# Reordering expert weight refills, the second token pair and the residual scaling in a streamed mixture-of-experts block

**Trace summary.** The page is one execution under the profiler, slowest core; times in us unless marked ns, Lnnn a source line. Parts: engine busy times, 40 slices in busy tenths (PEclk is TensorE's granted clock), DMA queues, the critical chain, the costliest instruction groups (busy, mean ns, idle before and its releaser), DMA issues.

```text
span 582.2 us, 8056 instructions
## 1 busy us (share of the span) xinstructions
PE 509.5 (88%) x3068; PEld 337.8 (58%) x3068; DVE 247.1 (42%) x466; ACT 184.8 (32%) x377; POOL 149.3 (26%) x129
## 2 busy tenths in 40 slices
PE   4999999999999996799844889999997887888894
PEld 3888766776676664588643545555554444445431
DVE  3300266796666654400652446333332230225266
ACT  3212255545554454212412122232221220221222
POOL 3444355364231311044001113122211111120100
PEclk9999999999999997799975899999999798899998
DMA  6523221952121125169995778999999999999673
GB/s 231 168 76 106 83 62 40 379 107 66 37 63 47 37 74 204 49 232 340 392 388 199 258 283 294 417 417 417 414 414 418 417 415 416 416 414 418 262 288 144
DMA packets 53239, 144.12 MB, mean 248 GB/s; under 512 B 11014, under 2 KB 27414, under 8 KB 45008
## 3 DMA queue, kind: packets, MB, share of 16 engines
q1 hardware_dynamic: 48160, 134.40, 60.4%
q0 software_dynamic: 5040, 9.18, 4.5%
HBM read 135.45 MB, written 16.27 MB: 261 GB/s over the span
## 4 chain that ended last, share of the span: by engine, by line
PE 38%; DMA 11%; DVE 4%; issue 3%; SPq 1%; ACT 0%; POOLq 0%; DVEq 0%
PE bank L1449 15%; DMA gate_w<-in_w_gate 9%; PE bank L1476 7%; PE bank L1436 2%; PE bank L1243 2%; DMA xe<-h_rows,idx_all 2%; PE bank L1244 2%; PE bank L1245 2%; PE bank L1559 1%; PE bank L1391 1%; PE bank L1571 1%; PE bank L1462 1%; PE bank L1451 1%; DVE hx L922 1%; PE bank L1568 1%
## 5 line engine op out<-in xcount | busy, mean ns | idle before, releaser
L1449 PE MATMUL bank<-gate_w,xeT 128*64 128x256 f32 x512 | 128.6, 409 | 22.3 <-issue 18.8
L1451 PE MATMUL bank<-up_w,xeT 128*64 128x256 f32 x512 | 128.8, 409 | 0.0
L496 POOL TENSOR_TENSOR w_lo<-raw,w_hi 128x1024 fp32r<-128x1024 f32 x32 | 80.5, 2515 | 130.9 <-ACT w_hi L610 130.9
L1449 PEld LDWEIGHTS bank<-gate_w,xeT 128*64 128x64 f32 x512 | 73.0, 148 | 59.1 <-issue 31.9
L1451 PEld LDWEIGHTS bank<-up_w,xeT 128*64 128x64 f32 x512 | 73.0, 147 | 0.0
L1063 DVE TENSOR_TENSOR silu_hid<-silu_hid,bank 64x256 f32<-64x256 f32 x32 | 13.5, 423 | 121.1 <-ACT silu_hid L744 121.0
L1476 PE MATMUL bank<-down_w,hidT 128*64 128x512 f32 x256 | 61.4, 599 | 1.8 <-issue 1.3
L744 ACT ACTIVATE silu_hid<-bank 64x256 f32<-64x256 f32 x32 | 12.0, 375 | 135.5 <-PE bank L1451 135.5
L1243 PE MATMUL bank<-xT_hi,w_hi 128*128 128x512 f32 x128 | 53.6, 418 | 0.8 <-ACT values L629 0.8
L610 ACT ACTIVATE w_hi<-raw 128x1024 fp32r<-128x1024 f32 x32 | 33.8, 1057 | 62.4 <-PE bank L1245 47.8
L1245 PE MATMUL bank<-xT_lo,w_hi 128*128 128x512 f32 x128 | 50.7, 396 | 0.0
(11 more groups left out here) (170 smaller groups left out, 806.8 us busy)
## 6 DMA issues: line engine op xcount, KB each, us to landing
gate_w<-in_w_gate SPq DMA_DIRECT2D x32, 1024.0 KB, 24.8
up_w<-in_w_up SPq DMA_DIRECT2D x32, 1024.0 KB, 24.4
down_w<-in_w_down SPq DMA_DIRECT2D x32, 1024.0 KB, 24.1
raw<-in_w_in SPq DMA_DIRECT2D x24, 512.0 KB, 3.8
expert_rows<-xe SPq DMA_DIRECT2D x1, 4096.0 KB, 15.1
raw<-in_w_out SPq DMA_DIRECT2D x8, 512.0 KB, 3.4
hx<-in_x SPq DMA_DIRECT2D x4, 512.0 KB, 5.3
h_rows<-hx SPq DMA_DIRECT2D x4, 512.0 KB, 11.5
```

Source lines behind the costliest of these rows:

```text
L496: nc.gpsimd.tensor_tensor(w_lo[:, slot, :], raw[:, slot, :], w_hi[:, slot, :].bitcast(F32), ALU.subtract).then_inc(s_lo, 1)
L1449: nc.tensor.matmul(GATE[h], xeT[:, m % 2, c, half(h)], gate_w[r][:, c, :], start=(c == 0), stop=(c == KD - 1))
L1451: mm = nc.tensor.matmul(UP[h], xeT[:, m % 2, c, half(h)], up_w[r][:, c, :], start=(c == 0), stop=(c == KD - 1))
```

**Starting point.**

| what | before |
|---|---|
| median of 3 runs | 590.65 us (583.29 to 591.75) |
| the profiled execution | 583.95 us, its span 582.2 us |
| PE busy | 509.5 us (88%) |
| DVE, ACT, POOL busy | 247.1, 184.8, 149.3 us |
| a gate, up or down load, issue to landing | 24.8, 24.4, 24.1 us |
| DMA, slices 25 to 37 (of 14.6 us each) | 414 to 418 GB/s but for slice 38 |

**Task.**

```python
h = layer_norm(alpha * x + mixer(x), ln1_g, ln1_b)
# top-1 of 4 groups, then top-2 of its 8 experts; cw is the gate of a row for an expert, 0 if not chosen
for g in range(4):
    hid = silu(einsum('bsd,edf->bsef', h, w_gate[g])) * einsum('bsd,edf->bsef', h, w_up[g])   # d 1024, f 256
    y = y + einsum('bsef,efd->bsd', hid * cw[..., None], w_down[g])
out = layer_norm(alpha * h + y, ln2_g, ln2_b)
```

**Patch.** On SyncE, gate and up of expert e are issued ahead of down of e - 1, and the down matrix of slot 6, with its wait for the scaled rows, moves from the turn of expert 9 to that of expert 8. On TensorE, the rows of the second pair are turned ahead of down(0), and VectorE and ScalarE follow that order. VectorE scales the residual tiles around the first expert's steps and not after each of experts 0 to 3. In the tail, TensorE adds the first choice for tile 2 alone, and no longer for tile 3, which VectorE adds.

```diff
+            def next_down(e):
+                sp.wait_ge(s_dn, e - RING + 1)
+                expert_matrix(e % RING, e, 2)
+
             for e in range(RING, E):
                 sp.wait_ge(s_gu, e - RING + 1)
                 expert_matrix(e % RING, e, 0)
                 expert_matrix(e % RING, e, 1)
-                sp.wait_ge(s_dn, e - RING + 1)
-                expert_matrix(e % RING, e, 2)
-                if e == RING + 2:
+                if e == RING + 1:
                     sp.wait_ge(s_scaled, T)
                     expert_matrix(6, 6, 2)
+                if e > RING:
+                    next_down(e - 1)
+            next_down(E - 1)
...
             silu(0)
-            for e in range(E):
+            silu(1)
+            turned_half(1)
+            first_half_out(0)
+            for e in range(1, E):
...
-                if e == 0:
-                    turned_half(1)
...
+            scaled_rows(0)
             turned_tokens(0)
+            scaled_rows(1)
             product(0)
             turned_out(0)
-            for e in range(E):
+            scaled_rows(2)
+            product(1)
+            turned_tokens(1)
+            second_half_out(0)
+            turned_out(1)
+            scaled_rows(3)
+            for e in range(1, E):
...
-                if e == 0:
-                    turned_tokens(1)
-                if e < T:
-                    scaled_rows(e)
...
             def add_rest(t):
                 n = T + t
-                if t < T // 2:
-                    dve.wait_ge(s_res1, t + 1)
+                if t != BY_PE:
+                    dve.wait_ge(s_res1, t + 1 if t < BY_PE else t)
...
             add_rest(0)
-            for t in range(1, T):
+            add_rest(1)
+            finished(0)
+            add_first(T - 1)
+            for t in range(2, T):
...
             turn_hidden(0)
+            turn_x(1)
             down(0)
             turn_hidden(1)
-            turn_x(1)
...
-                if t >= T // 2:
+                if t == BY_PE:
                     for j in range(2):
-                        nc.tensor.matmul(bank[:, b + j, :], first_diag[:, t - T // 2, :], first_y[:, t, j * 512:(j + 1) * 512],
+                        nc.tensor.matmul(bank[:, b + j, :], first_diag[:, :], first_y[:, t, j * 512:(j + 1) * 512],
                                          start=False, stop=False)
```

More of the change, by code:

```diff
@@ L219, in build @@
         gate_diag = at("gate_diag", [P, T, P], F32, spare + 8192)
-        first_diag = at("first_diag", [P, T // 2, P], F32, spare + 11264)
+        first_diag = at("first_diag", [P, P], F32, spare + 11264)
         last_gate = at("last_gate", [P, 2, 2, T], F32, spare + 10240)
@@ L303, in build @@
         PLACED = 8
+        BY_PE = T - 2
         def half(h):
@@ L1117, in last_places @@
                     ins = nc.vector.tensor_scalar(gate_diag[:, t, :], ident[:, :], gate[:, 1, t:t + 1], None, ALU.mult)
-                for t in range(T // 2, T):
-                    ins = nc.vector.tensor_scalar(first_diag[:, t - T // 2, :], ident[:, :], gate[:, 0, t:t + 1], None,
-                                                  ALU.mult)
+                ins = nc.vector.tensor_scalar(first_diag[:, :], ident[:, :], gate[:, 0, BY_PE:BY_PE + 1], None, ALU.mult)
                 then_place(ins)
```

**Estimate beforehand.** The weight stream bounds the kernel from about 366 to 545 us; before that, gaps from the issue order leave DMA engines idle. 6.8 + 1 = about 8 us off 590.65 us gives 582.5 us, between 574 and 588 us.

**Outcome.** The kernel now needs 0.73% less time.

| what | before | changed |
|---|---|---|
| median of 20 runs | 583.65 us (580.93 to 591.75) | 577.77 us (576.11 to 585.84) |
| ratio to before | 1 | 0.9927, 95% interval 0.9903 to 0.9951 |
| profiled execution, its span | 583.95, 582.2 us | 580.89, 579.2 us |
| PE waits for gate weights (320 to 582 us; after: 310 to 579 us) | 18.8 us, 9 times | 19.0 us, 9 times |

The three runs known at the time of the prediction had a median of 590.65 us; over 20 runs the kernel before has 583.65 us. The gain is 4.3 us by the ratio (583.65 x 0.0073) and 5.9 us by the medians. Six of the 20 executions of the kernel before (590.58 to 591.75 us, two of the first three among them) and two of the changed one's (585.84, 585.66 us) lie more than 1.5% above the fastest of their kernel, and the ratio goes without them.

What follows compares the result with a forecast made beforehand.

Steps and rivals of the forecast that it cites:

- The gaps in the weight stream: DMA engines before 366 us: idle in four stretches of 4 us, 2.5 + 1.7 + 1.2 + 1.4 = 6.8 us, all expected to close.
- the order of the issues and the wait for the scaled rows: SyncE's queue: refills held behind the preceding down product, then at slot six's down matrix, whose issue pair takes 10.65 us.
- the early turn only helped: Second pair turned before the first down product: next gather some 2 us sooner; not added, as the weights bind later.
- the second gap: Gap in the weight stream at 354 to 362 us, 2.6 us, expected to close once the rows are scaled early.
- the wait of 2.2 us: Matrix unit's wait for the next gather; the sooner gather was to take most of it, with nothing added to the sum.
- Gate and up sooner by one matrix: Gate and up come one 1 MB matrix sooner, 2.5 us at 416 GB/s; down comes later; 1 us counted.
- the slower alternative: At the end, down(30) waits 5 us behind the last gate and up, and gathers slow: 595 us; over 2% slower: 0.03.
- The tail: Matrix unit loses two products, VectorE gains one pass and had 1.02 us of waiting for the matrix unit; nothing counted.

**Why the prediction held in its time and not in its steps.**

The change made the kernel faster by 4.3 us by the ratio 0.9927 (0.9903 to 0.9951), with a median of 577.77 us against 583.65 us. The main cause is the early turn of the second pair of experts' tokens, which lets the next gather of rows start sooner and so frees the weight slots sooner. Put alone into the kernel before, it gave 577.60 us, ratio 0.9908 (0.9875 to 0.9941), all of the gain. The new order of the refills, which the prediction took for the heart of it, gained and lost about the same: with the order of before put back, the changed kernel took 577.08 us.

**Forecast 582.5 us, between 574 and 588; measured 577.77 us.** The forecast took 8 us off a median of 590.65 us, from three runs. Over 20 runs the kernel before has 583.65 us. The time fell within the range, but the gain was about half of the forecast: 4.3 us by the ratio, 5.9 us by the medians. A start too high and a gain too large partly cancelled, and that is luck.

**The gaps in the weight stream would close, 6.8 us.** This held. Between 326 and 366 us the kernel before moved 12.5 MB and the changed one 16.1 MB, 8.7 us of stream at 416 GB/s, and the stream ended about 8 us sooner. Both the order and the turn help to fill the gaps: with the old order the changed kernel moved 15.2 MB, and so did the early turn alone. (The last gap shows on the page before as well: of its slices, the 25th has 294 GB/s, and the steady stream is slices 26 to 37.)

**The gaps came from the order of the issues and the wait for the scaled rows; the early turn only helped.** This step failed, and with it the choice to add nothing for the turn. The early scaling alone took the wait and the second gap away and gave a ratio of 0.9989 (0.9953 to 1.0025). The changed kernel with the old order of refills kept 15.2 MB and all of the time, 577.08 us. The early turn alone, with SyncE still standing 9.9 us for the scaled rows, gave 5.0 us by the medians. What the prediction had wrong is the path. In the kernel before, the second pair is turned at 329.40 us, the gather of the third pair starts behind that, at 331.33 us, and takes 8.51 us. The third pair is turned at 339.88 us, and only then comes expert 1's down product, down(1), at 340.97 us, which releases the next refills. The wait of 2.19 us is only what expert 2's products left of the gather's time; the wait of 1.80 us ahead of these products and the granted clock of 0.59 and 0.56 that followed (0.50 is 1.2 GHz, and it had been 1.00) lie beside that path. The prediction had the gather start 2 us sooner, closed the account with the wait of 2.2 us, and did not follow the path to the refills. With the early turn alone the gather started 3.3 us sooner and was over within 4.9 us, and down(1) ran 7 us sooner. The change without its early turn was not run, so what the new order and the early scaling would bring together without it stays open.

**In the changed kernel the early turn gives about half of this.** The gather again took 7.68 us from its start at 328.43 us, and the third pair was turned at 336.15 us, 3.7 us sooner than before and 3.2 us later than with the early turn alone. Where the gather was slow, refills had been issued ahead of it. In the kernel before they were issued from 329.23 us and the gather took 8.51 us. In the changed kernel they were issued at 326.33 us, as gate and up no longer wait for a down product. With the new order, the early turn and the scaling where it was before, gates were again ahead and it took 7.89 us. The order is not alone in this: with the old order put back and the early scaling kept, a refill at 328.62 us was again ahead, as GpSimd's instruction ran until 329.33 us, and the gather took 8.78 us. Only with the turn alone did the instruction end (329.04 us) ahead of the next refill (329.17 us). That instruction took 1.85 us in the kernels with both the early turn and the early scaling and 1.00 us in the others; no run shows why. The Trainium skill, page "DMA: Bandwidth & Descriptors", section "Queues, rings and completion order", says that each DMA engine goes round-robin, by packets, between the queues that have work. The trace agrees in that packets of both queues move side by side between 333 and 337 us in the changed kernel (125 of weights, 224 of GpSimd's queue), but the first of GpSimd's moved only at about 333 us, 4.6 us after the gather's start, and what held them so long stays open.

**Gate and up sooner by one matrix: 1 us counted as a gain.** With what it did to the last down matrix this term had the wrong sign, and it is the largest error of the sum. At expert 30 the matrix unit runs the down product ahead of the last gate product, while the new order issues its matrix behind the last gate and up. The product waited 4.64 us and then took 3.68 us for 1.92, at a granted clock of 0.50. With that single down matrix refilled first, the kernel took 573.60 us, ratio 0.9835 (0.9807 to 0.9863): 4.2 us back by the medians, 5.4 us by the ratios. With the refills untouched and the last gate product run first, it took 574.80 us, ratio 0.9847 (0.9805 to 0.9889). The prediction saw this collision and put it into the slower alternative, at 595 us. It should have stood as a term in the sum: it happens in the same execution as the gain. The Trainium skill, page "TensorE: Matmul & The Clock Gate", section "HAM oscillation — how this bites in real kernels", describes a wait for a transfer after which the next tile's products start at the low clock; the trace agrees, with 3.68 us for 1.92.

**The tail: nothing counted.** From the start of the last expert product to the end of the last output pass the profiled executions took 25.8 us before (553.38 to 579.16) and 24.8 us after (551.25 to 576.09). Two other kernels tell the parts of this apart, as in both the read-back was issued 1.3 us ahead of that product. With the early turn alone and the old tail it was 25.8 us (546.21 to 571.99), with the old order of refills and the new tail 25.1 us (546.25 to 571.36). So the two edits of the tail bring about 0.7 us, which the sum lacked. In the changed kernel the read-back was issued at 543.46 us, 7.8 us ahead of that product, while the slow product down(30) still ran; the other 0.3 us may come from that.

What the runs leave of the sum, by the medians: the early turn alone 5.0 us; the whole change without its collision at the end 9.5 us (583.07 - 573.60); the collision costs 4.2 us of these. The traces, each of one execution, have the same order: from the first refill of slot 6 to the start of the last expert product it took 240.3 us before, 237.6 us with the early scaling alone, 233.6 us with the early turn alone, 234.5 us with the old order of refills in the changed kernel, 238.4 us in the changed kernel and 232.6 us in it with down(30) refilled first.

**What to carry to other kernels.**

When refills of a ring are reordered, set their order beside the order of the products at every place where the two differ, the last one or two above all: with nothing left to hide behind, one matrix out of order cost 4.2 us here. A gap in a prefetch stream is made by whatever holds the consumer that frees the buffers, so follow the chain from the late issue through the product that releases it to what that product waited for, before moving the issue. A wait shows only what is left of a late transfer after other work has covered part of it: here 2.19 us of waiting stood for a gather whose sooner start and shorter time moved the release by 7 us. And look at what a small transfer starts behind: the same gather took at most 4.9 us in the one kernel that issued it ahead of the next refills, and 7.7 to 8.8 us in the others.

**What was not expected.**

- Parts that do nothing or good alone can harm in pairs: the early scaling alone was not measurable, but the new order of refills without it made the kernel slower than before (1.0112, 1.0081 to 1.0143), with SyncE standing 20.9 us at one wait where it had stood 9.9.
- The granted clock fell after some waits and not after others. After 4.64 us it was 0.50 and a product took 3.68 us for 1.92. With the early scaling alone, waits of 0.47, 0.94 and 1.80 us in a row were followed by 4 us at 0.50. After waits of 1.87 us and of 2.15 us ahead of the last gate product, in the kernels with down(30) refilled first and with that product run first, it stayed at 1.00.
- The start of the experts, ahead of which none of these kernels was edited, lies between 311.4 and 318.9 us in the profiled executions, one of each kernel. That is more than the whole gain, and the profiled executions alone would have ranked kernels wrongly: the one with the last gate product first took 578.89 us, against a median of 574.80 us.
